# Prompt attention's score products as three products of rounded values and rests

## The chip, the cores and the metric

The kernel runs on one core of a Trainium2 chip. The metric is the device time of one execution in microseconds (us). The engines are named as in the profile: PE is TensorE (PEld its weight loads), DVE is VectorE, ACT is ScalarE, POOL is GpSimd and SP is SyncE, which here only issues transfers. An engine takes its instructions strictly in the order in which the program gives them to it, and waits on semaphores.

## What is computed

One inference step of a decoder layer, for a prompt of 512 rows and for a sample group of 8 x 4 rows that share all weights. The change is in the prompt's attention. There are eight query heads of group A (two key/value heads, four query heads to each) and four of group C (one key/value head), all of width 128. For each head the reference computes scores, adds a bias, takes a masked softmax and multiplies by the values:

```
s_w = jnp.einsum('btkgd,bskd->btkgs', qg, kw).astype(jnp.float32) * scale + pair_bias(rel_w)[None]
p_w = masked_softmax(s_w, ok_w[None, :, None, None, :])
o_w = jnp.einsum('btkgs,bskd->btkgd', p_w.astype(vw.dtype), vw)
```

Group A does this three times over: over 31 compressed keys, over the selected blocks of a first key set (`kslc`) and over a window of a second one (`kwin`); a gate weighs the three results. Group C does it once, over its own keys (`ck`), where only the keys that an indexer chose count. All inputs and outputs are float32.

## The kernel before, in words

The program is written engine by engine, with semaphores between them. Four stretches of it matter here.

**The column jobs.** The last 32 jobs of the input projection (`jobs[J0:]`) give 128 columns each, for all 544 rows: eight `asil`, four `csil`, four `cq`, eight `aq`, four `bin`, four `bsil`, counted `jj` from 0 to 31. Each takes 96 products of a rounded value or a rest (L1613 to L1615): the weights and the normalised rows are split into a value rounded to the type F32R and the rest that the rounding leaves, and a product is the sum rest x rounded, rounded x rest, rounded x rounded. ACT rounds the weights (L2126), DVE takes the rest (L2539). ACT and POOL run along the jobs with loops of their own; `prompt_blocks(jj)` (L2128) is where ACT does extra work of a job. Queries and keys end, transposed, in `aqT`, `cqT`, `kslcT`, `kwinT` and `ckT`.

**The end of the projection.** PE transposes the pooling rows (L1671, L1672), ACT copies them to `prw` (L2225, L2226). DVE finishes the last job. POOL then sends that job's block (L1192) and nine small outputs of `prw` (L1117), waits until every output that counts on the semaphore `d_out` has landed, drains, and goes to the wait for the next stage.

**Prompt attention.** There are 48 units `(grp, i, h)`: first group A, for query block `i` = 0 to 3 and in it heads 0 to 7, then group C, for `i` = 0 to 3 and heads 0 to 3. A unit of block `i` has 128 queries and `nk = 128 (i + 1)` keys. The engines are staggered:

- PE does, for n = 0, 1, ...: `qk(n)` (scores into PSUM, L1690 to L1694), `turn_p(n - 2)` (transposes of the probabilities, L1707 to L1710), `pv(n - 3)` (products with the values, L1726 to L1733). `qk(n)` waits until the scores of unit n - 1 are taken.
- DVE does `scores(n)` (bias and maximum, L2320 or L2713, then the negated maximum, L2708 or L2715), `norm(n - 1)` (L2723 to L2729), `take_win(n - 2)` (L2740, L2741), `gated(n - 3)` (L2749).
- ACT does `exps(n)` (L2239), then `take_slc(n - 2)` (L2247).
- POOL does nothing in this stage.

All score products here are plain float32: one `mm` over `kslcT` (L1691), one over `kwinT` (L1692), one over `ckT` (L1694). In the trace a plain float32 product shows as two matmuls and two weight loads.

**The sample stage.** After prompt attention all engines pass `after(.., 3)`, and SP, ACT and POOL begin to load the keys and values of the sample group.

```
for n in range(len(units) + 3):
    if n < len(units):
        qk(n)
    if 0 <= n - 2 < len(units):
        turn_p(n - 2)
    if 0 <= n - 3 < len(units):
        pv(n - 3)
```

Of the kernel before, what the change touches and what calls it, by code (L numbers as in the profile page):

```python
# [188 lines left out]
def build(nc, I, O):  # L189
# [3 lines left out]
    with ExitStack() as ctx:  # L193
# [29 lines left out]
        con = sb("con", P, NK)  # L223
        expd = sb("expd", TS, 3 * P)
# [3 lines left out]
        ascale = sb("ascale", P, KD * 9)  # L228
        gk = sb("gk", P, 4 * P)
# [9 lines left out]
        qf = sb("qf", P, P)  # L239
        zi = sb("zi", ID, DB * 32)  # L240
# [86 lines left out]

        smp, spos = region(base_free)
# [15 lines left out]
        for i in range(4):  # L344
# [88 lines left out]
        ixp_d, ixp_r, ixp_a, r_std, g_e, gs_in, iqh_in, pst_t, pst_ev, un_w = (  # L433
            sem(n) for n in ("ixp_d", "ixp_r", "ixp_a", "r_std", "g_e", "gs_in", "iqh_in", "pst_t", "pst_ev", "un_w"))
# [36 lines left out]
        q_ps = sem("q_ps")  # L471
        q_s = sem("q_s")
# [372 lines left out]

        def take_k(eng, copy, n, gt, s):
# [265 lines left out]
        def _(pool):  # L1112
# [65 lines left out]
            page = pages_of(pool, [pool.alloc_register(f"value_page{i}") for i in range(NPG)])  # L1178
            comp = {"kcmp": 0, "vcmp": 1, "kslc": 2, "vslc": 3}
            for j, (kind, b, t, c) in enumerate(jobs):  # L1180
# [58 lines left out]

            after(pool, 3)  # L1240
# [12 lines left out]
        def _(pe):  # L1253
# [184 lines left out]
            def hook(j):  # L1438
# [4 lines left out]
                if j == 6:  # L1443
# [4 lines left out]
                    last.then_inc(pst_t, 1)  # L1448
# [233 lines left out]
            def qk(u):  # L1682
                grp, i, h = units[u]
                nk = P * (i + 1)
                if u >= 1:
                    pe.wait_ge(q_s, u)
                if grp == "A":
                    q = aqT3[:, h, i * P:(i + 1) * P]
                    k = h // G
                    mm(bank[6][:, 0:8 * i + 7], q, kcP[:, 32 * k:32 * k + 8 * i + 7], start=True, stop=True)  # L1690
                    mm(bank[0][:, 0:nk], q, kslcT[:, k * T:k * T + nk], start=True, stop=True)  # L1691
                    mm(bank[1][:, 0:nk], q, kwinT[:, k * T:k * T + nk], start=True, stop=True).then_inc(q_ps, 1)  # L1692
                else:
                    mm(bank[0][:, 0:nk], cqT3[:, h, i * P:(i + 1) * P], ckT[:, 0:nk], start=True, stop=True).then_inc(q_ps, 1)  # L1694
# [228 lines left out]
        def _(act):  # L1923
# [154 lines left out]
            def hook(j):  # L2078
                nonlocal aux
                if j == 6:  # L2080
                    act.wait_ge(pst_t, 1)
# [45 lines left out]

            def prompt_blocks(jj):  # L2128
# [9 lines left out]
                elif jj == 17:  # L2138
                    act.wait_ge(cp_ps, 2)
                    mine(A(cxP[:, 0:62], bank[6][:, 256:318], ACT.Identity, bias=vecT[:, V_B2:V_B2 + 1]))  # L2140
                    A(cxP[:, 64:126], bank[6][:, 256:318], ACT.Square, bias=vecT[:, V_B2:V_B2 + 1]).then_inc(cp_ev, 1)
                elif jj == 20:
# [81 lines left out]
            act.wait_ge(pl_t, 1)  # L2224
# [24 lines left out]
            for n in range(len(units) + 2):  # L2249
                if n < len(units):  # L2250
# [60 lines left out]
        def _(v):  # L2311
# [381 lines left out]
            def scores(u):  # L2693
# [9 lines left out]
                if grp == "A":  # L2703
# [3 lines left out]
                    link(ttr(s[:, 512:512 + nk], bank[1][:, 0:nk], b3[:, h, off:off + nk], as_[:, a + 2:a + 3]))  # L2707
# [187 lines left out]
```

## Time and profile before

| | us |
|---|---|
| runs, median of 3 | 1874.83 |
| runs, lowest and highest | 1874.05, 1880.69 |
| profiled execution, span | 1873.7 |
| PE busy in it | 1709.0 |
| DVE busy in it | 1078.9 |
| ACT busy in it | 663.6 |
| POOL busy in it | 221.8 |

The span is what the profile records from the first to the last instruction of one execution; no separate time of that execution is given, so the span stands for it. It lies 1.1 us under the median. Prompt attention fills the span from about 1212.9 to 1390.2 us.

### The profile page before, as it was taken

To read this page: it belongs to the slowest core of one execution; us is meant where nothing else is said; L and a number is where in the kernel's file an instruction comes from. 1 tells how busy PE (TensorE), PEld (TensorE's weight loads), DVE (VectorE), ACT (ScalarE), POOL (GpSimd) and SP (SyncE) were. 2 spreads that over 40 slices of the span, in tenths; PEclk is the share of its full clock that TensorE was granted. 3 is DMA by queue.
4 is the path that set the end of the run, shared out by engine and by line. 5 is a ranking of instruction groups with operands and counts; after the bars stand their busy time and mean duration, and the time that the engine had idled before them with its cause. 6 is when DMAs were issued, how large, how long until landed. Compare 5 with 4: busy or idle time off the path is not lost.

```text
span 1873.7 us, 35178 instructions
## 1 busy us (share of the span) xinstructions
PE 1709.0 (91%) x13549; PEld 1499.6 (80%) x13549; DVE 1078.9 (58%) x2125; ACT 663.6 (35%) x1349; POOL 221.8 (12%) x412
## 2 busy tenths in 40 slices
PE   5899989999899989999999999899975787779997
PEld 3788878889898878899999999877743444479997
DVE  4666576556444566444667783878755787343331
ACT  4555565556622322233113321144433333231110
POOL 1000000000001001342000000000021072800000
PEclk9999999999899999999999999969976798779998
DMA  9978787995423222466553333360028598843331
GB/s 235 272 215 228 208 209 214 275 279 177 128 75 100 73 64 86 129 196 205 176 170 79 79 103 90 103 211 1 1 82 232 175 314 248 244 149 124 110 115 45
DMA packets 280578, 291.41 MB, mean 156 GB/s; under 512 B 33365, under 2 KB 241734, under 8 KB 278477
## 3 DMA queue, kind: packets, MB, share of 16 engines
q1 hardware_dynamic: 238433, 210.82, 40.0%
q0 software_dynamic: 20000, 62.03, 10.0%
q10 hardware_dynamic: 21978, 16.30, 3.2%
q8 instruction: 108, 1.77, 0.4%
q14 instruction: 59, 0.48, 0.1%
HBM read 272.74 MB, written 29.14 MB: 161 GB/s over the span
## 4 chain that ended last, share of the span: by engine, by line
PE 76%; DMA 6%; DVE 6%; issue 5%; SPq 4%; ACT 2%; POOLq 0%; ACTq 0%; POOL 0%; DVEq 0%
PE bank L1613 6%; PE bank L1615 6%; PE bank L1614 6%; PE bank L1366 4%; PE bank L1365 4%; PE bank L1367 4%; PE bank L1913 4%; PE bank L1915 3%; PE bank L1914 3%; PE bank L1657 3%; PE bank L1658 3%; PE bank L1659 3%; PE bank L1343 3%; PE bank L1316 2%; DMA kn<-in_cache_a_kv_dram 2%
## 5 line engine op out<-in xcount | busy, mean ns | idle before, releaser
L1613 PE MATMUL bank<-h_lo,hw_hi 128*128 128x272 f32 x1024 | 305.9, 299 | 0.9 <-DVE hw_lo L2539 0.9
L1615 PE MATMUL bank<-h_hi,hw_hi 128*128 128x272 f32 x1024 | 296.1, 289 | 0.0
L1614 PE MATMUL bank<-h_hi,hw_lo 128*128 128x272 f32 x1024 | 294.7, 288 | 0.0
L1365 PE MATMUL bank<-w1hi,xl 128*128 128x256 f32 x768 | 225.9, 294 | 5.7 <-DVE hraw L2417 3.9
L1366 PE MATMUL bank<-w1lo,xh 128*128 128x256 f32 x768 | 218.1, 284 | 0.0
L1367 PE MATMUL bank<-w1hi,xh 128*128 128x256 f32 x768 | 218.0, 284 | 0.0
L1613 PEld LDWEIGHTS bank<-h_lo,hw_hi 128*128 128x128 f32 x1024 | 192.7, 188 | 13.0 <-issue 12.2
L1614 PEld LDWEIGHTS bank<-h_hi,hw_lo 128*128 128x128 f32 x1024 | 193.2, 189 | 1.5 <-issue 1.0
L1615 PEld LDWEIGHTS bank<-h_hi,hw_hi 128*128 128x128 f32 x1024 | 192.6, 188 | 0.0
L2369 DVE TENSOR_TENSOR xd<-bank,xd 128x256 f32<-128x256 f32 (+1 forms) x256 | 90.3, 415 | 141.1 <-ACT xd L1987 140.6
L2539 DVE TENSOR_TENSOR hw_lo<-hw_raw,hw_hi 128x1024 fp32r<-128x1024 f32 x64 | 78.2, 1222 | 141.7 <-ACT hw_hi L2126 119.1
L1913 PE MATMUL bank<-mix_lo,wo_hi 128*128 128x272 f32 x512 | 150.3, 294 | 5.8 <-DVE mix_lo L2834 5.8
L1365 PEld LDWEIGHTS bank<-w1hi,xl 128*128 128x128 f32 x768 | 147.7, 192 | 7.9 <-issue 6.2
L1915 PE MATMUL bank<-mix_hi,wo_hi 128*128 128x272 f32 x512 | 148.7, 290 | 0.0
L1366 PEld LDWEIGHTS bank<-w1lo,xh 128*128 128x128 f32 x768 | 147.9, 193 | 0.4
L1914 PE MATMUL bank<-mix_hi,wo_lo 128*128 128x272 f32 x512 | 147.9, 289 | 0.0
L1367 PEld LDWEIGHTS bank<-w1hi,xh 128*128 128x128 f32 x768 | 147.8, 192 | 0.0
L1657 PE MATMUL bank<-pw_hi,h_lo 128*128 128x256 f32 x448 | 131.0, 292 | 0.0
L1658 PE MATMUL bank<-pw_lo,h_hi 128*128 128x256 f32 x448 | 128.2, 286 | 0.0
L1659 PE MATMUL bank<-pw_hi,h_hi 128*128 128x256 f32 x448 | 127.3, 284 | 0.0
L2374 DVE TENSOR_TENSOR xl<-xd,xh 128x512 fp32r<-128x512 f32 (+1 forms) x192 | 120.8, 685 | 2.2
L1763 PE MATMUL bank<-con,kn 128*128 128x128 f32 x448 | 75.3, 314 | 50.5 <-ACT kT L851 18.6
(422 smaller groups left out, 3553.3 us busy)
## 6 DMA issues: line engine op xcount, KB each, us to landing
wa<-in_w_ada_dram SPq DMA_DIRECT2D x48, 1024.0 KB, 7.6
hw_raw<-in_w_in_dram SPq DMA_DIRECT2D x64, 512.0 KB, 4.0
xnat<-in_cache_a_kv_dram SPq DMA_DIRECT2D x248, 128.0 KB, 7.0
pw_raw<-in_w_in_dram SPq DMA_DIRECT2D x16, 1024.0 KB, 7.1
vr<-in_cache_a_kv_dram POOLq DMA_DIRECT2D x128, 128.0 KB, 5.8
wo<-in_w_out_dram SPq DMA_DIRECT2D x8, 2048.0 KB, 11.9
w1c<-in_a_cmp_w_dram SPq DMA_DIRECT2D x16, 512.0 KB, 6.7
kn<-in_cache_a_kv_dram ACTq DMA_DIRECT2D x64, 128.0 KB, 4.2
```

Of the source, the lines that this page charges most:

```text
L1365: mm(o, lo, wh, start=at, stop=False, skip_group_check=True)
L1366: mm(o, hi, wl, start=False, stop=False, skip_group_check=True)
L1367: last = mm(o, hi, wh, start=False, stop=end, skip_group_check=True)
L1613: mm(o, wh, hl[:, k, tc], start=(k == 0), stop=False)
L1614: mm(o, wl, hh[:, k, tc], start=False, stop=False)
L1615: last = mm(o, wh, hh[:, k, tc], start=False, stop=(k == KD - 1))
L1657: mm(o, hl[:, k, tc], wh, start=(k == 0), stop=False)
L1658: mm(o, hh[:, k, tc], wl, start=False, stop=False)
L1659: last = mm(o, hh[:, k, tc], wh, start=False, stop=(k == KD - 1))
L1913: mm(o, wh[:, k, :], ml[:, k, cols], start=(k == 0), stop=False)
L1914: mm(o, wl[:, k, :], mh[:, k, cols], start=False, stop=False)
L1915: last = mm(o, wh[:, k, :], mh[:, k, cols], start=False, stop=(k == KD - 1))
```

## The change

Keys are split once, queries unit by unit. In the column jobs ACT rounds `kslcT` (jj 24), `kwinT` (jj 25), `ckT` (jj 26) and the queries of units 0 to 2 (jj 27); POOL takes the rests (its jobs 26 to 29). In prompt attention ACT rounds the queries of unit n + 2 ahead of the exponentials of unit n, and POOL takes their rests; three buffers `qh` and three `ql` go round. `qk` makes three products in place of each plain one and waits for the rest of its unit. At `i` = 0 the two key sets of group A go into one product of 2 x 128 columns in bank 0; group C takes at least 256 columns. The product with the compressed keys stays as it was. The semaphore `pst_t` goes; `pl_t` counts for both.

POOL takes up the rests of units 3 to 47 behind its drain, in the place where it went to `after(pool, 3)`.

```diff
+            def rest_q(n):
+
+                pool.wait_ge(qk_hi, 3 + n + 1)
+                if n >= 3:
+                    pool.wait_ge(q_ps, n - 2)
+                nc.gpsimd.tensor_tensor(ql[n % 3][:, :], unit_queries(n), qh[n % 3][:, :].bitcast(F32), ALU.subtract).then_inc(qk_lo, 1)
...
+                if j - J0 in (26, 27):
+                    x = (j - J0 - 26) * KVH * T
+                    pool.wait_ge(qk_hi, j - J0 - 25)
+                    nc.gpsimd.tensor_tensor(kP_lo[:, x:x + KVH * T], (kslcT, kwinT)[j - J0 - 26][:, :], kP_hi[:, x:x + KVH * T].bitcast(F32), ALU.subtract).then_inc(qk_lo, 1)
+                elif j - J0 == 28:
+                    pool.wait_ge(qk_hi, 3)
+                    nc.gpsimd.tensor_tensor(ck_lo[:, :], ckT[:, :], ck_hi[:, :].bitcast(F32), ALU.subtract).then_inc(qk_lo, 1)
+                elif j - J0 == 29:
+                    for n in range(3):
+                        rest_q(n)
...
             pool.wait_ge(d_out, 16 * outs)
             pool.drain().then_inc(ph_pool, 1)
 
+            for n in range(3, len(units)):
+                rest_q(n)
             after(pool, 3)
...
                 if u >= 1:
                     pe.wait_ge(q_s, u)
+                pe.wait_ge(qk_lo, 3 + u + 1)
+                q_hi, q_lo = qh[u % 3][:, :], ql[u % 3][:, :]
                 if grp == "A":
-                    q = aqT3[:, h, i * P:(i + 1) * P]
                     k = h // G
-                    mm(bank[6][:, 0:8 * i + 7], q, kcP[:, 32 * k:32 * k + 8 * i + 7], start=True, stop=True)
-                    mm(bank[0][:, 0:nk], q, kslcT[:, k * T:k * T + nk], start=True, stop=True)
-                    mm(bank[1][:, 0:nk], q, kwinT[:, k * T:k * T + nk], start=True, stop=True).then_inc(q_ps, 1)
+                    mm(bank[6][:, 0:8 * i + 7], unit_queries(u), kcP[:, 32 * k:32 * k + 8 * i + 7], start=True, stop=True)
+                    hi, lo = (v3(t_, "p (x k t) -> p x k t", x=2, k=KVH)[:, :, k, :] for t_ in (kP_hi, kP_lo))
+                    if i == 0:
+                        places = [(bank[0][:, 0:2 * nk].rearrange("p (x t) -> p x t", x=2), hi[:, :, 0:nk], lo[:, :, 0:nk])]
+                    else:
+                        places = [(bank[x][:, 0:nk], hi[:, x, 0:nk], lo[:, x, 0:nk]) for x in range(2)]
                 else:
-                    mm(bank[0][:, 0:nk], cqT3[:, h, i * P:(i + 1) * P], ckT[:, 0:nk], start=True, stop=True).then_inc(q_ps, 1)
+                    w = max(nk, 2 * P)
+                    places = [(bank[0][:, 0:w], ck_hi[:, 0:w], ck_lo[:, 0:w])]
+                for o, k_hi, k_lo in places:
+                    mm(o, q_hi, k_lo, start=True, stop=False)
+                    mm(o, q_lo, k_hi, start=False, stop=False)
+                    last = mm(o, q_hi, k_hi, start=False, stop=True)
+                last.then_inc(q_ps, 1)
...
+            def round_q(n):
+
+                if n >= 3:
+                    act.wait_ge(q_ps, n - 2)
+                act.copy(qh[n % 3][:, :], unit_queries(n)).then_inc(qk_hi, 1)
...
+                elif jj in (24, 25):
+                    x = (jj - 24) * KVH * T
+                    act.copy(kP_hi[:, x:x + KVH * T], (kslcT, kwinT)[jj - 24][:, :]).then_inc(qk_hi, 1)
...
             for n in range(len(units) + 2):
+                if 3 <= n + 2 < len(units):
+                    round_q(n + 2)
                 if n < len(units):
                     exps(n)
```

## Rows read from the trace of the kernel before

**Rows 1.** The page: span, and the chain that ended last by engine.
```profile
span 1873.7 us, 35178 instructions
PE 76%; DMA 6%; DVE 6%; issue 5%; SPq 4%; ACT 2%; POOLq 0%; ACTq 0%; POOL 0%; DVEq 0%
```

**Rows 2.** Windows: length; PE, PEld, DVE, ACT, POOL busy; granted clock; DMA; GB/s.
```profile
1150.00:1175.00 25.00, 25.00 (x201) 25.00 (x200) 8.48 (x18) 6.06 (x7) 0.00 (x0) 1.00 0.34 88
...
1215.00:1220.00 5.00, 1.65 (x6) 1.35 (x6) 2.78 (x13) 1.16 (x6) 2.68 (x6) 0.55 0.96 399
...
1240.00:1245.00 5.00, 5.00 (x19) 3.90 (x18) 2.46 (x16) 1.31 (x7) 0.00 (x0) 0.50 1.05 264
1245.00:1250.00 5.00, 5.00 (x20) 3.71 (x18) 2.90 (x19) 1.53 (x7) 0.00 (x0) 0.54 0.25 59
...
1260.00:1270.00 10.00, 10.00 (x68) 8.20 (x69) 9.18 (x52) 5.31 (x24) 0.00 (x0) 1.00 0.01 2
...
1360.00:1365.00 5.00, 4.68 (x15) 3.04 (x15) 3.58 (x16) 1.71 (x6) 0.00 (x0) 0.50 0.00 2
...
1375.00:1380.00 5.00, 3.99 (x22) 2.45 (x20) 4.42 (x16) 1.86 (x5) 0.00 (x0) 1.00 0.00 0
```

**Rows 3.** Timeline of DVE: first score instruction of a unit, idle time before it.
```profile
1229.11 0.17 DVE L2320 CUSTOM_DVE_ANT_0 SP<-bank,bias 128x7 f32<-128x7 f32 x1 [0.99 <-PE bank L1692]
...
1265.36 0.17 DVE L2320 CUSTOM_DVE_ANT_0 SP<-bank,bias 128x15 f32<-128x15 f32 x1 [0.18 <-PE bank L1692]
...
1291.65 0.19 DVE L2320 CUSTOM_DVE_ANT_0 SP<-bank,bias 128x23 f32<-128x23 f32 x1 [0.62 <-PE bank L1692]
...
1329.58 0.20 DVE L2320 CUSTOM_DVE_ANT_0 SP<-bank,bias 128x31 f32<-128x31 f32 x1 [1.16 <-PE bank L1692]
...
1377.67 0.69 DVE L2713 TENSOR_TENSOR SP<-bank,bias 128x512 f32<-128x512 f32 x1 [0.30 <-PE bank L1694]
```

**Rows 4.** The chain in order of time: the plain product of L1692 at each width.
```profile
1232.44 0.43 PE bank L1692 x2
...
1244.25 0.85 PE bank L1692 x2
...
1261.65 0.43 PE bank L1692 x2
...
1290.96 0.65 PE bank L1692 x2
...
1328.69 0.86 PE bank L1692 x2
```

**Rows 5.** Timeline of PE: rounded products of 256 columns, first and last of two runs.
```profile
329.73 0.28 PE L1367 MATMUL bank<-w1hi,xh 128*128 128x256 f32 x1
...
332.25 0.28 PE L1367 MATMUL bank<-w1hi,xh 128*128 128x256 f32 x1
...
671.40 0.41 PE L1658 MATMUL bank<-pw_lo,h_hi 128*128 128x256 f32 x1
...
675.88 0.41 PE L1658 MATMUL bank<-pw_lo,h_hi 128*128 128x256 f32 x1
```

**Rows 6.** Timeline of POOL (outputs of prw) and of PE (start of unit 3).
```profile
1217.85 4.51 POOL L1117 DMA_DIRECT2D out_dram<-prw  x9
...
1223.45 0.59 PE L1690 MATMUL bank<-kcP,aqT 128*128 128x7 f32 x2 [0.25 <-DVE as__150 L2708]
```

**Rows 7.** The tile prw: how long its transfers took to land.
```profile
DMA to landing us min/median/max: 4.5/4.6/5.1
```

**Rows 8.** Timeline of ACT and DVE beside unit 13's products on PE.
```profile
1261.39 0.35 ACT L2247 COPY PTP<-bank 128x256 f32<-128x256 f32 x1
...
1262.12 0.17 DVE L2320 CUSTOM_DVE_ANT_0 SP<-bank,bias 128x15 f32<-128x15 f32 x1
...
1263.71 0.75 DVE L2729 TENSOR_SCALAR SP<-SP,as__150 128x15 f32<-128x15 f32 x3
```

**Rows 9.** Groups by line, shapes apart: two inputs of 128x128; ACT's copy of 128x128.
```profile
L2579 DVE TENSOR_TENSOR wk<-wk,con 128x128 f32<-128x128 f32 x3 | 0.9, 293 | 0.1
...
L2247 ACT COPY PTP<-bank 128x128 f32<-128x128 f32 x12 | 2.9, 243 | 0.0
```

More of the change, by code:

```diff
@@ L223, in build @@
         con = sb("con", P, NK)
+        expd_at = top[0]
         expd = sb("expd", TS, 3 * P)
@@ L228, in build @@
         ascale = sb("ascale", P, KD * 9)
+        gk_at = top[0]
         gk = sb("gk", P, 4 * P)
@@ L239, in build @@
         qf = sb("qf", P, P)
+        zi_at = top[0]
         zi = sb("zi", ID, DB * 32)
@@ L326, in build @@
         as_ = att("as_", P, 64)
+        kP_lo = sb("kP_lo", P, 2 * KVH * T, F32R, at=base_free + 4 * (AH + CH) * T)
+        kP_hi = sb("kP_hi", P, 2 * KVH * T, F32R, at=big0 - 8 * KVH * T)
+        ck_lo = sb("ck_lo", P, T, F32R, at=base_free + 4 * (AH + CH + 2 * KVH) * T)
+        ck_hi = sb("ck_hi", P, T, F32R, at=gk_at)
+        qh = [sb(f"qh{i}", P, P, F32R, at=zi_at + 4 * P * i) for i in range(3)]
+        ql = [sb(f"ql{i}", P, P, F32R, at=expd_at + 4 * P * i) for i in range(3)]
         smp, spos = region(base_free)
@@ L432, in build @@
         ph_pe, ph_act, ph_dve, ph_pool = (sem(n) for n in ("ph_pe", "ph_act", "ph_dve", "ph_pool"))
-        ixp_d, ixp_r, ixp_a, r_std, g_e, gs_in, iqh_in, pst_t, pst_ev, un_w = (
-            sem(n) for n in ("ixp_d", "ixp_r", "ixp_a", "r_std", "g_e", "gs_in", "iqh_in", "pst_t", "pst_ev", "un_w"))
+        ixp_d, ixp_r, ixp_a, r_std, g_e, gs_in, iqh_in, pst_ev, un_w = (
+            sem(n) for n in ("ixp_d", "ixp_r", "ixp_a", "r_std", "g_e", "gs_in", "iqh_in", "pst_ev", "un_w"))
         su_tr = sem("su_tr")
@@ L471, in build @@
         q_ps = sem("q_ps")
+        qk_hi, qk_lo = sem("qk_hi"), sem("qk_lo")
         q_s = sem("q_s")
@@ L844, in take_p, with unit_queries @@
             last.then_inc(s, 1)
+        def unit_queries(n):
+            grp, i, h = units[n]
+            return (aqT3 if grp == "A" else cqT3)[:, h, i * P:(i + 1) * P]
         def take_k(eng, copy, n, gt, s):
@@ L1447, in hook @@
                         last = tr(bank[7][:, g * 120:(g + 1) * 120], bst[:, g * P:(g + 1) * P], con[0:120, 0:120])
-                    last.then_inc(pst_t, 1)
+                    last.then_inc(pl_t, 1)
                 if j > 0:
@@ L2080, in hook @@
                 if j == 6:
-                    act.wait_ge(pst_t, 1)
+                    act.wait_ge(pl_t, 1)
                     for g in range(4):
@@ L2141, in prompt_blocks @@
                     A(cxP[:, 64:126], bank[6][:, 256:318], ACT.Square, bias=vecT[:, V_B2:V_B2 + 1]).then_inc(cp_ev, 1)
+                elif jj in (24, 25):
+                    x = (jj - 24) * KVH * T
+                    act.copy(kP_hi[:, x:x + KVH * T], (kslcT, kwinT)[jj - 24][:, :]).then_inc(qk_hi, 1)
+                elif jj == 26:
+                    act.wait_ge(m_free, J0 + 20)
+                    act.copy(ck_hi[:, :], ckT[:, :]).then_inc(qk_hi, 1)
+                elif jj == 27:
+                    act.wait_ge(si_ps, 7)
+                    for n in range(3):
+                        round_q(n)
                 elif jj == 20:
@@ L2223, in _ @@
             hook(njobs)
-            act.wait_ge(pl_t, 1)
+            act.wait_ge(pl_t, 2)
             act.copy(prw[0:16, 0:512], bank[6][0:16, :]).then_inc(pl_c, 1)
@@ L2706, in scores @@
                     ttr(s[:, 0:nk], bank[0][:, 0:nk], b3[:, h, off:off + nk], as_[:, a + 1:a + 2])
-                    link(ttr(s[:, 512:512 + nk], bank[1][:, 0:nk], b3[:, h, off:off + nk], as_[:, a + 2:a + 3]))
+                    link(ttr(s[:, 512:512 + nk], bank[1][:, 0:nk] if i else bank[0][:, nk:2 * nk], b3[:, h, off:off + nk], as_[:, a + 2:a + 3]))
                     V.tensor_scalar(as_[:, a + 3:a + 6], as_[:, a:a + 3], -1.0, None, ALU.mult).then_inc(q_s, 1)
```

## The prediction

> **What bounds the kernel now.** I read the page first: a span of 1873.7 us whose last-ending chain lies on PE for 76% [rows 1]. The change touches two stretches, so the windows came next. In the last column jobs PE is busy in all 25.00 us of a window while ACT has 6.06 and DVE 8.48 [rows 2]: what ACT and POOL get there is hidden as long as PE's operands stay early. In prompt attention PE is also almost always busy, but at two clocks. The granted clock is 0.50 (1.2 GHz) from about 1216 to 1248 us, behind a window in which PE had been busy for 1.65 of 5.00 us; it is 1.00 (2.4 GHz) after that, 0.50 once more around 1360 to 1365, and 1.00 from there to the end of the stage [rows 2].
>
> Then DVE's timeline, unit by unit, for the question whether a shorter `qk` can be used at all: a unit's scores wait for its products, and the idle time in brackets is what PE makes DVE wait [rows 3]. In group A it is 0.99 us at i = 0 (units 4 to 7), nothing to 0.35 at i = 1, nothing to 0.71 in units 16 to 19, 0.62 in units 20 to 23, 0.63 to 1.16 at i = 3; in C at i = 3 it is 0.30. So PE is the limit at i = 0 and 3 and late in i = 2, and DVE nearly is at i = 1.
>
> **The products.** A plain product of 128, 256, 384, 512 columns takes 0.43 (at 1.2 GHz), 0.43, 0.65, 0.86 us (at 2.4 GHz), and one of 256 columns at 1.2 GHz 0.85 us [rows 4]. A rounded one of 256 columns takes (332.25 - 329.73) / 21 = 0.120 us at 2.4 GHz (22 in the run) and (675.88 - 671.40) / 21 = 0.213 us at 1.2 GHz (22 in the run, weights changing each time as here) [rows 5]. At 2.4 GHz that is 256 columns of 0.107 us plus 0.013, so I estimate 0.173 for 384 and 0.226 for 512. Three of them against a plain product, per key set:
>
> - i = 0 at 1.2 GHz, both sets together: 2 x 0.43 - 3 x 0.213 = 0.21 us saved a unit.
> - i = 1: 0.43 - 0.36 = 0.07 a set at 2.4 GHz; 0.85 - 0.64 = 0.21 at 1.2 GHz.
> - i = 2: 0.65 - 0.52 = 0.13. i = 3: 0.86 - 0.68 = 0.18.
> - C at i = 0: half of 0.43 against 0.36, that is 0.15 lost.
>
> What of this reaches the end: units 3 to 7 all of it, 5 x 0.21 = 1.1. Unit 8, at 1.2 GHz, 2 x 0.21 = 0.4. Units 9 to 15 no more than DVE's wait and 0.14 each: three units wait at all, 0.4. Units 16 to 19: 0.26 each, less where DVE waits 0.00, 0.17 and 0.21: 0.6. Units 20 to 23: 4 x 0.26 = 1.0. Units 24 to 31: 8 x 0.36 = 2.9. Sum for A 6.4. In C the next product waits for the scores of the unit before, so products and scores alternate and a saving counts fully until DVE's other work fills the round: i = 0 loses 0.45 in three units (the first waits for ACT anyhow), i = 1 gains 0.6 (two units at 1.2 GHz), i = 2 0.6 (one at 1.2 GHz), i = 3 four times 0.18 = 0.7. Sum for C 1.4. **Gain: 7.8 us.** Bounds: 5 us, if the early savings are lost to the loads of six weights in place of four; 9.5 us, if DVE gives way everywhere.
>
> **The start.** POOL's order is what I take to be the largest single cost. The rests of units 0 to 2 are taken in job 29, some 20 us early. That of unit 3 stands behind the drain, and the drain behind the landing of the nine `prw` outputs. Those are issued until 1217.85 + 4.51 = 1222.36 us, the last at about 1221.8 [rows 6]; they land 4.6 us after their issue [rows 7], so at 1226.4. Then the drain, one subtraction and the signal to PE. No row shows an elementwise operation on POOL. The nearest is DVE's with two inputs of 128x128, 0.293 us [rows 9]; I take 0.5, with bounds of 0.3 and 1.5. PE would then start unit 3 at 1226.4 + 0.7 = 1227.1 us, where it started at 1223.45 before [rows 6]: **3.7 us lost**, 3.4 to 5.0 with the bounds. `qk(3)` stands ahead of `turn_p(1)` and `pv(0)` on PE, so nothing else runs there meanwhile, and PE is the limit right behind it, so nothing of it is made up. The savings of units 0 to 2 vanish in this wait, which is why they are not in the sum.
>
> **Unit by unit.** ACT gets a 128x128 copy a unit, 0.24 us by its own copies [rows 9]; it works for 5.31 us in 10.00 [rows 2] and the copy falls into the time in which it waits for DVE. Nothing. Without that cover it would be 0.24 x 45 = 11 us. POOL's subtraction of unit 15 can begin when ACT's copy of unit 10's probabilities and the rounding behind it are done, 1261.39 + 0.35 + 0.24 = 1262.0 us [rows 8, 9], and PE needs it two rounds later, at about 1267: nothing, unless it takes over 5 us. PE's extra wait is met by then; nothing.
>
> **The jobs.** ACT gets two roundings of 1024 columns, one of 512 and three of 128, about 4 us over four jobs in which it is idle for three quarters of the time. POOL gets the rests, where it had waits. The roundings stand ahead of those of the next weights on ACT, but these are wanted a job later. DVE's rest of the weights comes behind ACT's rounding, with the same room. No DMA is added or moved past another one; the output of job 29 is issued ahead of the three rests. Nothing; 2 us if a job of PE should run out of weights.
>
> **The sum:** 1873.7 + 3.7 - 7.8 = 1869.6 in the profiled execution; the median stands 1.1 above it: **1870.7 us**, 0.2% under 1874.8. A measurement of this kernel can tell about 0.5% (9.4 us) from no change, so this is no change.
>
> **Where a rule speaks against it.** POOL's subtraction reads two tiles of SBUF while DVE works. In the rows it would begin at 1262.0 us, beside scores that begin at 1262.12 and read PSUM and one tile; the normalisation, three operations within SBUF, follows at 1263.71 [rows 8]. The Trainium skill, "SBUF — State Buffer", section "SBUF: two separate sides", says that VectorE in its two-port mode or with two SBUF inputs and GpSimd lock a common port pair against each other for a whole instruction. By that rule only an overlap with the normalisation costs anything, and the rows put the subtraction ahead of it. The same notes, "GPSIMD Engine Reference", section "Performance versus the Vector engine", give GpSimd twice VectorE's time for two inputs; an estimate from that is 0.6 us here, by which the start would lose 3.8.
>
> **The rivals.**
>
> - *Clock.* With less work in a round PE's clock returns later than in unit 8 or 9, or stays at 1.2 GHz in C. Against it: at i = 1 PE has work without a gap, and a stretch with 3.99 busy of 5.00 us kept 1.00 [rows 2]. For it: C fell with little less. A unit of i = 1 at 1.2 GHz takes some 2 us more, one of C up to 0.6 more; two of the first or eight of the second make 4 to 5 us: 1875. Chance 0.17.
> - *The clock returns sooner, or the start costs less.* If the denser rounded products bring 2.4 GHz back within i = 0, five units save up to 0.8 us each; if the outputs land at once, 3.7 us are not lost. 1866 to 1867. Chance 0.12.
> - *POOL against DVE, slower than before.* Place: the normalisation (L2729). If the subtraction runs into it, because it takes over 1263.71 - 1262.0 = 1.7 us or starts that much later, DVE is held, by up to a subtraction a unit. At 0.4 us and 45 units that is 18 us: 1889. It decides where DVE is the limit. Chance 0.07.
> - *The products are not faster*, since their six weight loads show: the gain halves and a start of 5 us takes it back, 1876. Chance 0.05.
>
> **How the numbers follow.** The forecast has 0.59, with 1868 to 1873 by its bounds. The range 1865 to 1879 holds the forecast and all rivals but the third, with some room for clocks in the sample stage, which begins at another time. Faster by over 0.5% (under 1865.5) needs the second rival and the upper bound of the gain: 0.08. Slower by over 0.5% (over 1884.2) is the third rival and a clock that stays low through i = 1: 0.10. The rest, 0.82, is no change.
>
> **What would show it.** Right: in POOL's timeline a first subtraction behind the drain at about 1226.5 us; PE idle or waiting ahead of unit 3 for some 4 us; L1690 to the first transpose shorter by 0.36 us in units 24 to 31; DVE's wait for PE in them down to 0.8 us; window rows of the last jobs with PE still at 25.00; the stage ending some 4 us earlier. Wrong: PE waiting for POOL in later units; granted clock of 0.50 beyond 1255 us or in C beyond 1365; DVE's L2729 longer than 0.75 us for three.

## The result and the profile after

In twenty runs each, in turns, the changed kernel took a median of 1882.84 us (1874.09 to 1891.98) and the kernel before 1878.23 us (1869.56 to 1891.64). The ratio is 1.0034, with a 95% interval of 1.0018 to 1.0050: the changed kernel is about 0.3% slower. That is under the 0.5% that the forecast called no change, but it lies on the other side than forecast, and above the range. Some of the distance to the forecast is the start from which it counted: the three runs known then had a median of 1874.83 us, the twenty have 1878.23, 3.4 us more. The other 8.7 us lie between the 4.1 us that it was to save and the 4.6 us that it cost (1882.84 - 1878.23). The profiled execution of the changed kernel has a span of 1878.2 us, that of before 1873.7 [rows 1].

Where the time went is read from prompt attention. DVE takes the negated maxima (L2771 in group A, L2778 in C) at the end of each unit's scores. From the first such row, of unit 0, to the last, of unit 47, the changed kernel needs 1394.84 - 1220.79 = 174.05 us. The kernel before needs 1384.80 - 1218.07 = 166.73 us, so the stage is 7.32 us longer. DVE's timeline, first of the kernel before (units 0, 2, 3 and 47), then of the kernel after (units 0 to 3 and 47):

```profile
1218.07 0.17 DVE L2708 TENSOR_SCALAR as__150<-as__150 128x3 f32<-128x3 f32 x1
...
1223.22 0.17 DVE L2708 TENSOR_SCALAR as__150<-as__150 128x3 f32<-128x3 f32 x1
...
1225.77 0.17 DVE L2708 TENSOR_SCALAR as__150<-as__150 128x3 f32<-128x3 f32 x1
...
1384.80 0.15 DVE L2715 TENSOR_SCALAR as__150<-as__150 128x1 f32<-128x1 f32 x1
```

```profile
1220.79 0.17 DVE L2771 TENSOR_SCALAR as__150<-as__150 128x3 f32<-128x3 f32 x1
...
1223.12 0.17 DVE L2771 TENSOR_SCALAR as__150<-as__150 128x3 f32<-128x3 f32 x1
...
1225.45 0.17 DVE L2771 TENSOR_SCALAR as__150<-as__150 128x3 f32<-128x3 f32 x1
...
1242.19 0.17 DVE L2771 TENSOR_SCALAR as__150<-as__150 128x3 f32<-128x3 f32 x1
...
1394.84 0.15 DVE L2778 TENSOR_SCALAR as__150<-as__150 128x1 f32<-128x1 f32 x1
```

Between unit 2 and unit 3 lie 16.74 us where there were 2.55. The chain of waits of the kernel after, in order of time, says what they are:

```profile
1224.57 4.70 DMA out_dram<-prw
...
1229.38 9.95 POOLq L1271
...
1239.53 0.46 POOL ql L1200
1239.98 0.14 issue
1240.12 0.56 PE bank L1726 x2
```

The landing of the last `prw` output takes 4.70 us, much as it did [rows 7]. But then GpSimd's queue spends 9.95 us in L1271. That line is `pool.drain()`. Only then comes the first subtraction (L1200) and behind it PE's unit 3. The trace of the kernel *before* has the same instruction with the same duration; nobody waited for it there, so it stood in no chain and in no view of waits. Asked for by its line, it shows; the view of one line, first of before (L1238), then of after (L1271), gives least, median and greatest duration in ns and the start:

```profile
L1238 POOLq DRAIN  x1: 9954/9954/9954, 1226.7 to 1226.7; - x1
```

```profile
L1271 POOLq DRAIN  x1: 9954/9954/9954, 1229.4 to 1229.4; - x1
```

The windows of the kernel after show the hole and the clock (columns as in [rows 2]):

```profile
1230.00:1235.00 5.00, 0.00 (x0) 0.00 (x0) 0.00 (x0) 0.00 (x0) 0.00 (x0) 0.50 1.09 392
...
1260.00:1265.00 5.00, 5.00 (x22) 3.96 (x19) 3.35 (x21) 1.73 (x8) 0.46 (x1) 0.50 0.01 2
1265.00:1270.00 5.00, 5.00 (x21) 4.36 (x21) 3.46 (x22) 2.08 (x11) 0.46 (x1) 0.51 0.00 0
1270.00:1275.00 5.00, 4.93 (x39) 4.36 (x38) 4.64 (x26) 3.33 (x15) 0.65 (x2) 1.00 0.00 0
```

Between 1230 and 1235 us no engine computes. The granted clock goes from 0.50 (1.2 GHz) to 1.00 (2.4 GHz) only at about 1270 us, when the scores of unit 10 have just ended, where in the kernel before it did so at about 1250, at the end of unit 9 [rows 2].

The savings of the products are there beside it. DVE's wait for PE at i = 3 (unit 29) is 0.83 us where it was 1.16, and at i = 2 (unit 21) 0.39 where it was 0.62 [rows 3]. DVE's timeline of the kernel after:

```profile
1306.32 0.19 DVE L2383 CUSTOM_DVE_ANT_0 SP<-bank,bias 128x23 f32<-128x23 f32 x1 [0.39 <-PE bank L1738]
...
1341.81 0.20 DVE L2383 CUSTOM_DVE_ANT_0 SP<-bank,bias 128x31 f32<-128x31 f32 x1 [0.83 <-PE bank L1738]
```

Unit by unit, from one negated maximum to the next and against the kernel before, the 7.32 us are: units 1 and 2 -0.49; unit 3 +14.19; units 4 to 9 -1.87; units 10 and 11, the first of them still at 1.2 GHz, +1.66; units 12 to 15 -0.50; units 16 to 23 -1.52; units 24 to 31 -2.62; in C units 32 to 35 +0.41, 36 to 39 -0.53, 40 to 43 -0.79, 44 to 47 -0.62.

### The profile page after: what moved, and what is told of

The parts are those of the page before. It is cut to its first block, busy times and chain, and to the rows that moved or that the text cites. A ratio compares the mean times of both kernels' runs of the same rounds, so it can differ in the third digit from the quotient of the medians.

```text
span 1878.2 us, 35487 instructions
## 1 busy us (share of the span) xinstructions
PE 1693.0 (90%) x13605; PEld 1502.5 (80%) x13605; DVE 1083.1 (58%) x2125; ACT 675.1 (36%) x1400; POOL 249.3 (13%) x463
## 4 chain that ended last, share of the span: by engine, by line
PE 74%; DMA 7%; DVE 6%; SPq 4%; issue 4%; ACT 3%; POOLq 1%; ACTq 1%; POOL 1%; DVEq 0%
PE bank L1648 6%; PE bank L1650 6%; PE bank L1649 6%; PE bank L1400 4%; PE bank L1401 4%; PE bank L1402 4%; PE bank L1958 4%; PE bank L1960 4%; PE bank L1959 3%; PE bank L1692 3%; PE bank L1693 3%; PE bank L1694 3%; PE bank L1378 3%; PE bank L1351 2%; DMA kn<-in_cache_a_kv_dram 2%
## 5 line engine op out<-in xcount | busy, mean ns | idle before, releaser
L1692 PE MATMUL bank<-pw_hi,h_lo 128*128 128x256 f32 x448 | 131.9, 294 | 0.0
L2037 ACT CAST xh<-xd 128x512 fp32r<-128x512 f32 (+1 forms) x192 | 113.2, 618 | 15.8 <-DVE xd L2432 13.3
```

The source lines that it names most:

```text
L1692: mm(o, hl[:, k, tc], wh, start=(k == 0), stop=False)
```

## The experiments

The first four start from the changed kernel, the two that count drains from the kernel before, the other four from the changed kernel with the rests first (`e2_rests_first`). "The stage" is the time from the scores of unit 0 to those of unit 47: 166.73 us before, 174.05 after. Three kernels (`e2_rests_first`, `e5_early_drain`, `e6_c_rests_later`) were run 8 to 12 times and have a ratio; the others ran once, and one time of a whole execution says little here, so of those only the stage and single rows are read.

**The drain behind the rests** (`e1_drain_last`), **the rests first** (`e2_rests_first`). The first moves only the drain behind the loop; the second moves the waits for the landing behind it too:

```diff
             pool.wait_ge(d_out, 16 * outs)
-            pool.drain().then_inc(ph_pool, 1)
             for n in range(3, len(units)):
                 rest_q(n)
+            pool.drain().then_inc(ph_pool, 1)
```

```diff
                 out(O["b_pool_s"][0, b, 11:15, :], prw[DT * b:DT * b + DT, 512:1024])
+            for n in range(3, len(units)):
+                rest_q(n)
             for i in range(4):
                 pool.wait_ge(st_out[i], 16 * len(range(i, len(staged), 4)))
             pool.wait_ge(d_out, 16 * outs)
             pool.drain().then_inc(ph_pool, 1)
-            for n in range(3, len(units)):
-                rest_q(n)
```

> GpSimd takes the rests of units 3 to 47 behind the landing of its outputs as in the changed kernel, but ahead of its drain, which comes last in the stage. Theory (the drain itself holds GpSimd for about 10 us): the first rest of unit 3 starts at once behind the landing, about 9 us after the issue of the first prw output, and TensorE starts unit 3 some 4 to 5 us after the end of unit 2's scores, where the changed kernel shows 14.7 us; the stage is about 10 us shorter than in the changed kernel. Rival 1 (not the drain but the transfers of that time, which go on until about 1247 us, hold GpSimd's next operation): the wait stays at 14 to 15 us. Rival 2 (only the landing counts, 3.7 us, and the rest of the 14 us lies with ScalarE's roundings): the wait stays too, and the waits view names ScalarE as the releaser of the rests.

> GpSimd takes the rests of units 3 to 47 directly behind the issue of its last output; the waits for the landing and the drain come behind the last rest. Theory (the drain costs 10 us and the landing 4): TensorE no longer waits for a rest, the stall of 14.2 us of unit 3 is gone and the savings of the products (some 6.7 us over units 3 to 47) are left, so that the stage from the scores of unit 0 to those of unit 47 is 6 to 8 us shorter than in the kernel before, and the time about 1870 to 1872 us where the kernel before has 1878: ratio 0.996 to 0.997. Rival (traffic holds GpSimd, not its order): unit 3 still waits 5 to 14 us and the time is that of the kernel before or above. Second rival (the drain's 10 us come back at the end of the stage, where the sample stage waits for GpSimd's signal): the savings show within the stage, but the other engines then wait some 5 us more at its end.

With the drain last, unit 3 takes 4.20 us more than in the kernel before in place of 14.19, and the stage 162.87 us: the landing alone is what the forecast had reckoned, and it is the drain that takes the other 10 us. POOL's timeline of that kernel shows the first rest right behind the landing, while the transfers of that time go on as before (a DMA share of 1.16 in 1230 to 1235 us, 1.09 in the kernel after):

```profile
1222.45 4.50 POOL L1132 DMA_DIRECT2D out_dram<-prw  x9
1231.41 1.27 POOL L1200 TENSOR_TENSOR ql<-aqT,qh 128x128 fp32r<-128x128 f32 x3 [4.46 <-DMA out_dram<-prw]
```

With the rests first there is no stall at all: unit 3 is 0.22 us shorter than before, the stage takes 160.17 us, 6.56 less than before. The median of twelve runs was 1868.23 us against 1875.78 of the kernel before: ratio 0.9958, interval 0.9942 to 0.9974. POOL's timeline of it, then DVE's at the scores of units 0 and 47:

```profile
1215.42 4.50 POOL L1132 DMA_DIRECT2D out_dram<-prw  x9
1219.94 0.91 POOL L1200 TENSOR_TENSOR ql<-aqT,qh 128x128 fp32r<-128x128 f32 x2
```

```profile
1215.64 0.17 DVE L2772 TENSOR_SCALAR as__150<-as__150 128x3 f32<-128x3 f32 x1
...
1375.81 0.15 DVE L2779 TENSOR_SCALAR as__150<-as__150 128x1 f32<-128x1 f32 x1
```

So the order on GpSimd turns the change from 0.3% slower to 0.4% faster. The drain, now behind unit 47's rest, began at 1369.6 us and took 10.30 us. That ends at 1379.9, some 4 us behind unit 47's scores (1375.8), while PE and DVE still have its products and outputs to do: DVE's last operation of the stage (L2813) starts at 1381.22, 5.41 us behind those scores, and in the kernel before it starts 5.42 us behind them (1390.22 - 1384.80), so no loss at the end of the stage shows.

**More drains** (`e3_more_drains`), **an early drain** (`e5_early_drain`). Each adds a drain to the changed kernel, order unchanged:

```diff
                     for n in range(3):
                         rest_q(n)
+                        if n == 0:
+                            pool.drain()
...
+            pool.drain()
             pool.drain().then_inc(ph_pool, 1)
```

```diff
             for o, i in small_loads[1]:
                 pool.dma_start(o, i).then_inc(s_con2, 16)
+            pool.drain()
```

> The changed kernel with a second drain right behind the drain of the stage's start, and a third one in job 29 between the rests of units 0 and 1, where nobody waits for GpSimd for some 20 us. Theory A (a drain costs about 10 us of its own, wherever it stands): the second drain of the pair takes another 10 us, the stall of unit 3 grows from 14 to about 24 us, and the two rests of job 29 stand 10 us apart. Theory B (a drain waits for something that was started before it, such as the nine output transfers or the traffic on the queues, and is otherwise short): the second takes under 1 us, the stall stays at 14 us, and the time between the rests in job 29 shows only what was in flight there. Theory C (its cost depends on what GpSimd did before): the two drains differ from the third.

> The changed kernel, order unchanged, with one more drain on GpSimd right at the start of its program, behind its first loads, where nobody waits for it. Theory (what costs 10 us is the first drain of the execution on GpSimd; later ones are short): the early drain takes about 10 us, that at the start of prompt attention 1 us or less, unit 3's stall falls from 14.2 to 5 to 5.5 us (landing plus 1 us), the stage from the scores of unit 0 to those of unit 47 to about 164 us as with the drain in job 29, and the time to about 1872 to 1874 us. Rival (a drain waits for what has gathered on GpSimd before it, over 100 output transfers here): the early one is short, that at the stage's start still takes 10 us, the stall stays at 14 us and the time is that of the changed kernel.

Of the first run's theories, A (10 us wherever a drain stands) and B (the stall stays at 14 us) fell; C, that the cost depends on what GpSimd did before, was left, and did not say on what. The drain in job 29 took 10.12 us; the pair that followed 23 us later took 0.95 and 0.05 us, and unit 3 was 5.28 us longer than before, not 24 or 14 (stage 163.79 us): the 4.20 of the landing, with the 0.95 and 0.05 of the two drains, make 5.20. The view of a line, the three drains of this kernel:

```profile
L1227 POOLq DRAIN  x1: 10122/10122/10122, 1199.2 to 1199.2; - x1
...
L1273 POOLq DRAIN  x1: 947/947/947, 1232.5 to 1232.5; - x1
...
L1274 POOLq DRAIN  x1: 46/46/46, 1233.5 to 1233.5; - x1
```

That looked like a cost of the first drain alone, and the early drain was to show it. It fell: the early one took 11.02 us, and the one at the stage's start still 9.95. Unit 3 was 14.33 us longer than before, the median 1882.63 us, ratio 1.0051 (1.0031 to 1.0072), as slow as the changed kernel.

**Seven drains** (`e9_seven_drains`), **drains by count** (`e10_drains_by_count`). Both add drains to the kernel before the change, to see what makes one long:

```diff
                     pool.dma_start(d_sel, wrkE[:, :]).then_inc(iqh_in, 16)
+                    pool.drain()
+                    pool.drain()
...
                     pool.dma_start(d_mix[:, blk * TT:(blk + 1) * TT], (sq, rs)[n % 2][:, :]).then_inc(sx_out[n % 2], 16)
+                    if n in (len(silj) - 4, len(silj) - 3):
+                        pool.drain()
...
             pool.drain().then_inc(ph_pool, 1)
+            pool.wait_ge(q_s, 12)
+            pool.drain()
+            pool.wait_ge(q_s, 40)
+            pool.drain()
```

```diff
                 pool.wait_ge(kc_ok, g + 1)
+                if g in (2, 6, 7, 12):
+                    pool.drain()
...
                     pool.wait_ge(m_free, j + 1)
+                    if n in (0, 1, 6, 14):
+                        pool.drain()
```

> The kernel before the change (nothing of the change in it), with GpSimd's drain in more places, all of them where nobody waits for GpSimd: two in a row behind the output of the selection (about 1104 us), one behind each of two outputs of mixed (some 76 us and 13 us later, one transfer issued in between), the one that was there (behind ten more transfers), one when the scores of unit 11 are taken and one when those of unit 39 are taken (nothing but waits in between, some 20 and 110 us). A drain in the run with the added drain in job 29 took 10.1 us, the next one 23 us later 0.95 us and a third directly behind that 0.05 us; one at the start of the program took 11.0 us and did not shorten the next one, 1200 us later. Theory T (it is the time since GpSimd's last drain that makes it long): the first takes 10 us, its twin 0.05, that 76 us later some 10 us or a part of it, that after 13 us about 1 us, and the last, after 110 us of waiting, 10 us again. Theory W (it is the instructions issued since, of whatever kind): the first 10 us, its twin 0.05, those with transfers in between 1 to 10 us by their number, and the last two, with nothing in between, under 0.1 us. Theory S (some other state: one that a place has, not the time nor the work): no order of this kind.

> The kernel before the change with eight more drains on GpSimd, placed by the number of transfers that it has issued since the drain before: about 21 (152 us), 4 (261 us), 1 (294 us), 10 to 12 (420 us), some 14 (499 us), 1 (507 us), 6 (555 us), 9 (610 us), and the one that was there, behind some 150. They stand on GpSimd's way, so the kernel itself may be slower; only the drains' own times are read. Theory N (a drain costs about 0.1 us for each transfer issued since the last drain, up to a limit near 10 us): 1 us for ten to fourteen, well under 1 us for one to six where the last has landed, about 2 for 21, and 10 for the one at the end. Theory K (the cost is fixed near 10 us whenever over some dozen transfers lie between): nearly 10 us for 21 and perhaps for 14, 1 us or less for the rest. Theory F (what counts is a transfer still in flight, as in the two drains of 2.45 us right behind an output): drains behind waits that ended long after the last transfer take 1 us or less whatever the number, and the last one nevertheless takes 10 us, which would then be unexplained.

In the first, the drain behind the selection took 9.88 us, its twin 0.05, the two right behind an output of `mixed` 2.47 and 2.43, the old one 0.95, and the last two, with nothing but waits since, 0.05 each, although 106 us lie between them. That is theory W, the work since the last drain, but for the two of 2.4 us, which are long for one transfer; theory T fell. In the second, the number of transfers that GpSimd had issued since its last drain, counted in its timeline, stands against the drain's time (those counts differ a little from the ones expected):

| transfers since the last drain | drain, us | us for each |
|---|---|---|
| 0 (twice, after waits) | 0.05 | |
| 1 | 0.119 | 0.119 |
| 4 | 0.364 | 0.091 |
| 5 | 0.453 | 0.091 |
| 9 | 0.772 | 0.086 |
| 11 (the old drain in the first kernel) | 0.949 | 0.086 |
| 13 | 1.106 | 0.085 |
| 17 | 1.457 | 0.086 |
| 139 | 9.934 | 0.071 |
| 200 (the kernel before) | 9.954 | 0.050 |

Lines of the second kernel, with 17, 13 and 139 transfers:

```profile
L1163 POOLq DRAIN  x1: 1457/1457/1457, 154.0 to 154.0; - x1
...
L1163 POOLq DRAIN  x1: 1106/1106/1106, 421.6 to 421.6; - x1
...
L1242 POOLq DRAIN  x1: 9934/9934/9934, 1232.1 to 1232.1; - x1
```

So theory N holds: some 0.086 us for each transfer that GpSimd issued since its last drain, with a limit near 10 us (an estimate: 9.93 / 0.086, about 115 transfers; nothing between 17 and 139 was measured). It is the number and not the bytes: the 4 transfers were of `kcb`, the 13 were 5 of these and 8 of `xq`, which are four times as large, and the price of each is nearly the same. The view of the DMA of that kernel (count, size of one, median us to land):

```profile
xq<-in_x_prompt_dram POOLq DMA_DIRECT2D x8, 512.0 KB, 8.3
...
compressed<-kcb POOLq DMA_DIRECT2D x16, 128.0 KB, 5.3
```

Drains close behind an issue are longer than that: 2.43 and 2.47 us with one transfer, 3.67 with 11, 11.02 with the nine loads at the start, and 0.46 with one that was issued some 4 us before. Theory F, that a transfer still in flight counts, so has a part in these; what sets the size of that part stays open, for the 11.02 above all.

**No rests in C** (`e4_no_rests_c`), **later rests in C** (`e6_c_rests_later`), **rests twice** (`e8_rests_twice`). All three start from the kernel with the rests first:

```diff
-            for n in range(3, len(units)):
+            for n in range(3, 32):
...
-                pe.wait_ge(qk_lo, 3 + u + 1)
+                pe.wait_ge(qk_lo, 3 + min(u, 31) + 1)
+                pe.wait_ge(qk_hi, 3 + u + 1)
```

```diff
                     pool.wait_ge(q_ps, n - 2)
+                if n > NUA:
+                    pool.wait_ge(q_s, n - 1)
```

```diff
                 nc.gpsimd.tensor_tensor(ql[n % 3][:, :], unit_queries(n), qh[n % 3][:, :].bitcast(F32), ALU.subtract).then_inc(qk_lo, 1)
+                pool.wait_ge(qk_lo, 3 + 2 * n + 1)
+                nc.gpsimd.tensor_tensor(ql[n % 3][:, :], unit_queries(n), qh[n % 3][:, :].bitcast(F32), ALU.subtract).then_inc(qk_lo, 1)
...
-                pe.wait_ge(qk_lo, 3 + u + 1)
+                pe.wait_ge(qk_lo, 3 + 2 * (u + 1))
```

> As the kernel with the rests ahead of the landing and the drain, but GpSimd takes no rests in group C (units 32 to 47); TensorE makes the same three products there, the second with an old rest, so the scores of C lack the small part of their own query. Theory (GpSimd's subtraction and VectorE's bias addition with two SBUF inputs slow each other in C): VectorE's bias addition of 256 columns goes back from 0.52 to 0.69 us to the 0.42 us of the kernel before, that of 384 columns from 0.66 to 0.77 to 0.56, and units 36 to 43 become 0.1 to 0.3 us shorter each. Rival (the additions are longer for another reason, such as the reading of a bank that TensorE has just filled): they stay at 0.52 us and above.

> The kernel with the rests ahead of the landing and the drain, and in group C (from its second unit) GpSimd's rest of unit n also waits until the scores of unit n - 2 are done, so that it falls beside VectorE's normalisation and not beside its mask addition. Theory (only the operation with two SBUF inputs collides): VectorE's mask addition goes back to 0.42 us at 256 and 0.56 us at 384 columns, nothing else gets longer, and units 36 to 43 become some 0.7 us shorter in all, as they were without the rests; the time is 1867 to 1869 us, not to be told from that of the kernel with the rests first. Rival (the normalisation collides as well, or TensorE now waits for the rest): the normalisation of 256 columns goes above its 0.353 us or the waits view names GpSimd ahead of the products, and the units of C stay or become longer.

> The kernel with the rests ahead of the landing and the drain, every unit's subtraction done twice by GpSimd (twice the suspected cost). Theory (in group A the subtraction has a unit's time of slack, in C it slows VectorE's mask addition): units 4 to 31 stay within 0.05 us each, units 36 to 43 become 0.1 to 0.2 us longer each, since a second mask addition or normalisation is hit; the stage takes some 1 to 2 us more than the 160.2 us with single subtractions. Rival (the rests are close to the limit of the round): units of A become longer by up to 0.46 us each, some 10 us in all, and TensorE waits for GpSimd.

DVE's groups by shape in C, the mask addition and the normalisation of 256 columns (busy time, then mean ns), first of the kernel before, then of the one after, then with no rests in C, then with later rests:

```profile
L2320 DVE CUSTOM_DVE_ANT_0 SP<-SP,maskC 128x256 f32<-128x256 f32 x4 | 1.7, 425 | 0.1
...
L2729 DVE TENSOR_SCALAR SP<-SP,as__150 128x256 f32<-128x256 f32 x4 | 1.4, 352 | 0.1
```

```profile
L2383 DVE CUSTOM_DVE_ANT_0 SP<-SP,maskC 128x256 f32<-128x256 f32 x4 | 2.4, 604 | 0.1
...
L2792 DVE TENSOR_SCALAR SP<-SP,as__150 128x256 f32<-128x256 f32 x4 | 1.4, 354 | 0.1
```

```profile
L2385 DVE CUSTOM_DVE_ANT_0 SP<-SP,maskC 128x256 f32<-128x256 f32 x4 | 1.7, 425 | 0.1
```

```profile
L2386 DVE CUSTOM_DVE_ANT_0 SP<-SP,maskC 128x256 f32<-128x256 f32 x4 | 1.7, 424 | 0.1
...
L2795 DVE TENSOR_SCALAR SP<-SP,as__150 128x256 f32<-128x256 f32 x4 | 1.9, 486 | 0.1
```

The mask addition reads two tiles of SBUF. It takes 0.604 us in the changed kernel, where GpSimd subtracts beside it (0.538 in that with the rests first, from which these runs start), and 0.425 without the subtractions: shown. The rows of the changed kernel say how:

```profile
1367.67 0.42 DVE L2776 TENSOR_TENSOR SP<-bank,bias 128x256 f32<-128x256 f32 x1
...
1367.91 0.45 POOL L1200 TENSOR_TENSOR ql<-cqT,qh 128x128 fp32r<-128x128 f32 x1 [2.41 <-ACT qh L2177]
1368.13 0.52 DVE L2383 CUSTOM_DVE_ANT_0 SP<-SP,maskC 128x256 f32<-128x256 f32 x1
...
1369.90 0.46 POOL L1200 TENSOR_TENSOR ql<-cqT,qh 128x128 fp32r<-128x128 f32 x1 [1.54 <-ACT qh L2177]
1370.02 0.62 DVE L2383 CUSTOM_DVE_ANT_0 SP<-SP,maskC 128x256 f32<-128x256 f32 x1
```

The mask addition ends 0.28 us behind the end of the subtraction in both pairs (1368.65 and 1368.36, 1370.64 and 1370.36), wherever it began; the bias addition (L2776), with one input in PSUM, keeps its 0.42 us beside a subtraction. Without the subtractions C (scores of unit 31 to unit 47) takes 40.92 us in place of 41.68. Units 36, 37 and 41 to 43 are 0.10 to 0.22 us shorter each, as expected; units 38 to 40 are not (0.03 at most), and in 38 and 39 the granted clock had fallen in both kernels. Later rests give the mask addition its 0.424 us back, but then the normalisation goes from 0.354 to 0.486, which the rival of that run had said; C still takes only 41.22, some 0.5 us less, and not the same or longer as that rival had it. The time (1869.25 us, ratio 0.9968, 0.9950 to 0.9986, twelve runs) can't be told from that with the rests first. The Trainium skill, "SBUF — State Buffer", section "SBUF: two separate sides", lets GpSimd and VectorE lock each other out both where VectorE has two SBUF inputs and where it works in its two-port mode; these rows agree with both halves, for the normalisation grows by 0.065 us for each 128 columns more in the kernel before, the mask addition by 0.133. Subtracting twice leaves units 5 to 31 as they were (within 0.03 us, but for the clock in units 10 and 11), so GpSimd has room there; unit 3 grows by 0.53, since its rest, the first in the stage, is late, and C by 0.65. Of that 0.65, unit 40 alone has 0.53, in which the granted clock was 0.50 in that run and 0.94 with single rests, and unit 41, with 0.85 against 1.00, has 0.13; the other six of units 36 to 43 are within 0.01. So the 0.1 to 0.2 us a unit that the theory expected of a second subtraction there did not show.

**Plain products** (`e7_plain_products`). Roundings, rests and their waits stay, in the kernel with the rests first; the products are plain again:

```diff
...
-                for o, k_hi, k_lo in places:
-                    mm(o, q_hi, k_lo, start=True, stop=False)
-                    mm(o, q_lo, k_hi, start=False, stop=False)
-                    last = mm(o, q_hi, k_hi, start=False, stop=True)
+                for o, keys_ in places:
+                    last = mm(o, unit_queries(u), keys_, start=True, stop=True)
```

> The kernel with the rests ahead of the landing and the drain, all roundings and rests kept with their waits, but one plain float32 product per key set as before the change, with the rounded keys (so the scores lack the keys' small part). It prices ScalarE's and GpSimd's work alone. Theory (that work costs nothing in group A and some 0.8 us in C by the mask addition): the stage from the scores of unit 0 to those of unit 47 takes 166.7 to 168.5 us, as in the kernel before or up to 1.5 us more; granted clock back in unit 8 or 9 as before, if it was the shorter products that delayed it. Rival (the unit-by-unit work costs more, and the products gain more than 6.6 us): 170 us or more.

Units 1 to 31 are within 0.02 us of the kernel before, one by one, but for unit 9, in which the clock came back sooner (-1.82 us). The stage takes 163.71 us, 3.0 less than before, below what either theory said: 1.82 of it is unit 9, the rest lies in C. In C, units 38 to 40 are 1.41 us shorter than before with the same plain products, because the granted clock stays at 1.00 in windows where it had been 0.50 [rows 2]. This kernel's windows:

```profile
1355.00:1360.00 5.00, 3.39 (x16) 1.90 (x16) 4.66 (x20) 2.72 (x12) 1.03 (x3) 1.00 0.00 0
1360.00:1365.00 5.00, 3.98 (x22) 2.35 (x20) 4.41 (x17) 2.22 (x8) 1.25 (x3) 1.00 0.01 2
```

The two kernels with added drains settle what in C is clock. They have the plain products of the kernel before and no rests, and their granted clock was 1.00 all through C; they need 41.36 (`e9_seven_drains`) and 41.35 us (`e10_drains_by_count`) for it, where the kernel before needs 43.11. Windows of the second:

```profile
1360.00:1365.00 5.00, 3.44 (x15) 1.79 (x13) 4.59 (x24) 2.15 (x9) 0.00 (x0) 1.00 0.01 3
1365.00:1370.00 5.00, 3.94 (x20) 2.40 (x20) 4.53 (x19) 1.72 (x6) 0.00 (x0) 1.00 0.01 2
```

## Why the prediction was wrong, step by step

**The start** failed. It reckoned 3.7 us: the landing of the outputs, one subtraction and the signal, with the drain named and given no time of its own. The stall is 14.19 us. The landing is right: with the drain out of the way it costs 4.20 us, within the bounds of 3.4 to 5.0 (a subtraction of 1.5 us makes the upper one 4.7, not 5.0). What was missing is the drain's 9.95 us, and this was a row of the trace before the change; the prediction went by the views of waits, where it does not stand because nobody waited for it. Moving the rests ahead of it and of the landing removes all 14 us. With 13.7 in that term (14.19 less the 0.49 saved in units 1 and 2, which the stall swallows) the sum would have been 1873.7 + 13.7 - 7.8 = 1879.6 us, slower than before; the profiled execution has 1878.2.

**The products in A** were right. Units 4 to 31 without 10 and 11 save 6.51 us; with the rests first, without a stall, units 3 to 31 without 10 and 11 save 6.06. The forecast had 6.4 from unit 3 on. Two of its terms missed and partly cancel: unit 9 was taken for one at 2.4 GHz, but its product at 1248.90 us still took 0.86 us before the change, and it saved 0.41 where at most 0.14 was allowed; unit 20 saved nothing where 0.26 was put. Units 24 to 31 save 0.33 each (0.36 forecast), i = 0 saves 0.21 (0.21, where 2 x 0.43 - 3 x 0.213 is 0.22), i = 2 0.22 to 0.24 in five units and next to nothing in units 18 and 20 (0.26).

**The products in C** were over-sized: 1.4 us forecast, 0.35 measured, as the difference between 41.58 us of the changed kernel and 41.93 with plain products, both at a granted clock of 1.00 there. i = 0 loses 0.14 a unit (0.15 forecast) and i = 3 gains 0.16 (0.18). At i = 1 and 2 only unit 40 gains (0.12) as long as the subtractions lengthen DVE's mask addition. Without them, the kernel with no rests in C against `e10_drains_by_count`, the gain is there: 0.08 and 0.07 us in units 36 and 37 (0.07 forecast), 0.11 to 0.13 in units 40 to 43 (0.13). The rests cost more than the products bring: with plain products they add 0.58 us to C (41.93 against 41.35), so that at equal clock C is 0.23 us longer after the change (41.58 against 41.35), not 1.4 shorter. The 1.53 us that C gains on the kernel before are all clock (43.11 against 41.35 with the same products).

**POOL against DVE** was a rival, placed at the normalisation. Its mechanism is real, its place was wrong: the text held that only the normalisation could collide and passed over C's mask addition, which has two SBUF inputs as well. It costs 0.58 us in C with plain products (41.93 against 41.35) and 0.76 with rounded ones (41.68 against 40.92), not 18; in A, where the normalisation was to collide, its times stay as they were (0.482 us at 512 columns before and after). It also shows in the jobs: DVE's addition of 128x128 within SBUF (L2588) took 1.47 us beside the three early rests, where it takes 0.29; PE has work enough there.

**The clock** came back 20 us later in this execution. Most of that is the stall; counted in units it came back just behind unit 10 and not at the end of unit 9, which cost 1.66 us in units 10 and 11, as that rival said. But the runs don't lay it at the change. In the ten other profiles the unit in which the granted clock rose is, with rounded products, 8 (`e5_early_drain`, `e6_c_rests_later`), 9 (`e1_drain_last`, `e3_more_drains`), 10 (`e2_rests_first`, `e8_rests_twice`) or 11 (`e4_no_rests_c`), and with plain ones 8 (`e7_plain_products`, `e9_seven_drains`) or 9 (`e10_drains_by_count`, like the kernel before). In C, PE was busy for 3.79 us of 1355 to 1360 in the kernel before, in which the clock began to fall (0.88), and for 3.44 of 1360 to 1365 in `e10_drains_by_count`, which kept 1.00. What decides either was not tried. One reading was off: the fall at the start of the stage does not stand behind PE's 1.65 us of 1215 to 1220. In the first half of that window PE did nothing, and the granted clock was already 0.59 there.

**Unit by unit** and **the jobs** were right: nothing in A (plain products with all rests kept leave units 1 to 31 as they were, but for the clock in unit 9), and from POOL's output of the selection to the scores of unit 0 it is 1218.07 - 1103.99 = 114.08 us before and 1220.79 - 1106.72 = 114.07 after. A subtraction took 0.456 us; 0.5 had been taken. The 0.6 us that was an estimate from the Trainium skill ("GPSIMD Engine Reference", "Performance versus the Vector engine") is too high here: 0.456 against DVE's 0.293 [rows 9] is a factor of 1.6. At 1024 columns the factor holds: 2.40 us for the rest of a key set on GpSimd (`kP_lo`) against 1.22 for DVE's rest of the weights (`hw_lo`).

The rest of the span moves by some microseconds from run to run whatever the kernel: from unit 47's scores to the end it is 484.8 to 488.9 us in the three profiles without the change and 483.4 to 490.4 in those with it. That is why the span differs by 4.5 us while the stage differs by 7.3.

## What to carry to other kernels

Before work is put behind an instruction on a queue, ask the trace for that instruction's own row, by its line: drains, waits and issues that nobody has waited for so far stand in no chain, yet they have durations. Put work that another engine needs ahead of drains and landings, and leave those for the end. What one instruction costs is told by moving it alone. What is luck of the clock is told by runs that differ in nothing but it: here kernels with the old products, with and without the added work.

## What was not expected of the hardware

- GpSimd's drain took some 0.086 us for each transfer that GpSimd had issued since its last drain, whatever its size (4 to 17 transfers), about 10 us from 139 on, and 0.05 us when there were none. Waiting in between did not count (0.05 us after 106 us of it), subtractions hardly (9.95 us with none or 6 of them, 10.30 and 10.47 with 51). PE, ACT and DVE drain in 0.02 to 2.2 us in the kernel before.
- A long drain is not a wait for landings: with the rests first it began 150 us behind the last transfer of GpSimd, and took 10.30 us.
- A subtraction on GpSimd lengthens two of DVE's operations beside it: that with two SBUF inputs from 0.425 to 0.604 us, the normalisation from 0.354 to 0.486. The bias addition from PSUM and one tile keeps its 0.42. The other way round one row shows it: with later rests a subtraction that began inside a normalisation took 0.553 us in place of 0.456.
